# Token slots of an expert dealt over the partitions in steps of eight

### Which function is being tuned?

```python
def hier_moe(xn, w_router_group, w_router_expert, w_gate, w_up, w_down):
    t = xn.reshape(-1, D_MODEL)                       # 520 x 1024, f32
    lg = (t @ w_router_group).astype(jnp.float32)     # 4 groups
    pg = jax.nn.softmax(lg, axis=-1)
    g = jnp.argmax(lg, axis=-1)
    p_g = jnp.max(pg, axis=-1, keepdims=True)
    le = (t @ w_router_expert).reshape(-1, N_GROUPS, EXPERTS_PER_GROUP)
    le_g = jnp.einsum('nge,ng->ne', le, jax.nn.one_hot(g, N_GROUPS))
    top_v, top_i = lax.top_k(le_g, TOP_K_IN_GROUP)    # the best 2 of 8
    w_sel = jax.nn.softmax(top_v, axis=-1) * p_g
    eid = g[:, None] * EXPERTS_PER_GROUP + top_i
    combine = jnp.einsum('nk,nke->ne', w_sel, jax.nn.one_hot(eid, N_EXPERTS))
    def expert_step(acc, ew):
        wg, wu, wd, cw = ew                           # 1024x256, 1024x256, 256x1024
        h = jax.nn.silu(t @ wg) * (t @ wu)
        return acc + cw[:, None] * (h @ wd), None
    y, _ = lax.scan(expert_step, jnp.zeros(t.shape), (w_gate, w_up, w_down, combine.T))
    return y
```

### Which lines change?

The numbers that a slot is compared with are no longer 0 to 127 along the row, but a permutation of them. Column p now holds the slot that stands at partition p: within each expert's 64 partitions, slot s stands at partition s % 8 * 8 + s // 8. Slots 0 to 7 stand at partitions 0, 8, 16, ..., 56 of the expert's half, slots 8 to 15 one partition further, and so on. `holder`, which needs plain numbers in order, reads the same row through a view that undoes the permutation. The number of instructions and their shapes are otherwise the same.

```diff
-    seg["iota128"] = np.tile(p[None], (P, 1))
+    seg["slot_at"] = np.tile((p // SL * SL + p % 8 * 8 + p % SL // 8)[None], (P, 1))
...
-        iota128 = cut(rt, 1472, P)
+        slot_at = cut(rt, 1472, P)
+        in_order = slot_at.rearrange("p (h b a) -> p h a b", h=2, b=8)
...
-            cseg("iota128", iota128).then_inc(S["logc_in"], 16)
+            cseg("slot_at", slot_at).then_inc(S["logc_in"], 16)
...
-                        dve.tensor_scalar(picked[m][0:n, e * SL:(e + 1) * SL], iota128[0:n, 0:SL], place_in[0:n, m, e:e + 1],
+                        dve.tensor_scalar(picked[m][0:n, e * SL:(e + 1) * SL], slot_at[0:n, 0:SL], place_in[0:n, m, e:e + 1],
                                           rf[0:n, t:t + 1], ALU.is_equal, ALU.mult).then_inc(S["slot_ready"], 1)
...
-                        dve.tensor_scalar(in_slot[:, i, m, :], iota128, slot[:, i, m:m + 1], None, ALU.is_equal)\
+                        dve.tensor_scalar(in_slot[:, i, m, :], slot_at, slot[:, i, m:m + 1], None, ALU.is_equal)\
                             .then_inc(S["slot_ready"], 1)
...
-                        dve.tensor_scalar(holder[:, t, :], iota128, float(t * P), last_token, ALU.add, ALU.is_equal)\
+                        dve.tensor_scalar(holder[:, t, :].rearrange("p (h a b) -> p h a b", h=2, a=8), in_order,
+                                          float(t * P), last_token, ALU.add, ALU.is_equal)\
                             .then_inc(S["slot_ready"], 1)
```

### What did one profiled run look like?

How to read it: one execution, slowest core, us unless ns; L and a number is a source line. 1 busy time by engine, 2 the same in 40 slices (tenths; PEclk the granted TensorE clock), 3 DMA queues, 4 the chain that set the end, 5 groups by cost and what they waited for, 6 DMA issues and landing times.

```text
span 599.1 us, 8410 instructions
## 1 busy us (share of the span) xinstructions
PE 550.2 (92%) x2970; PEld 321.9 (54%) x2970; DVE 278.3 (46%) x694; ACT 168.1 (28%) x386; POOL 158.0 (26%) x187
## 2 busy tenths in 40 slices
PE   6999999999999988999999999999996968789994
PEld 4798799897765645554555944333332323234321
DVE  5887677978304799623458531121120111111235
ACT  7445343414302656731322210010110000000013
POOL 0488788410001098610000021111120111101003
PEclk9999999999999999999999798999997989989997
DMA  7890342579575930039905759999999999999966
GB/s 279 275 288 30 121 142 83 181 244 312 190 210 174 400 137 3 3 97 383 401 38 185 307 161 369 408 419 419 420 422 421 420 420 420 421 421 421 381 241 249
DMA packets 48215, 163.48 MB, mean 273 GB/s; under 512 B 8674, under 2 KB 22058, under 8 KB 36888
## 3 DMA queue, kind: packets, MB, share of 16 engines
q1 hardware_dynamic: 41360, 144.93, 64.1%
q0 software_dynamic: 6528, 17.01, 7.8%
q10 hardware_dynamic: 288, 1.05, 0.4%
HBM read 151.06 MB, written 19.76 MB: 285 GB/s over the span
## 4 chain that ended last, share of the span: by engine, by line
PE 48%; DMA 16%; SPq 11%; DVE 7%; POOL 3%; issue 3%; ACT 3%; DVEq 0%; POOLq 0%; ACTq 0%
PE bank L1141 10%; DMA ring<-in_w_up_dram 10%; PE bank L1065 9%; SPq L537 7%; PE bank L1168 4%; DMA x<-q_rows 3%; SPq L550 3%; DMA ring<-results 2%; PE bank L1016 2%; PE bank L930 2%; PE bank L813 2%; PE bank L835 2%; POOL ring L2213 2%; PE bank L836 2%; PE bank L840 2%
## 5 line engine op out<-in xcount | busy, mean ns | idle before, releaser
L1141 PE MATMUL bank<-ring,work 128*64 128x512 f32 x512 | 120.6, 626 | 17.7 <-DMA ring<-in_w_up_dram 17.7
L1141 PEld LDWEIGHTS bank<-ring,work 128*64 128x64 f32 x512 | 39.3, 144 | 95.5 <-issue 82.7
L1518 DVE TENSOR_TENSOR work<-work,bank 128x256 f32<-128x256 f32 x16 | 6.7, 422 | 133.7 <-ACT work L1453 133.7
L756 PE MATMUL bank<-split 128*128 128x384 f32 x192 | 66.1, 344 | 0.1
L1168 PE MATMUL bank<-ring,work 128*64 128x512 f32 x256 | 58.5, 598 | 7.6 <-ACT work L1457 7.6
L757 PE MATMUL bank<-split 128*128 128x384 f32 x192 | 64.3, 335 | 0.0
L2280 POOL DMA_INDIRECT work<-hn_rows,tbl x15 | 15.2, 1016 | 106.5 <-PE bank L1151 91.2
L1065 PE MATMUL bank<-ring 128*128 128x512 f32 x96 | 42.9, 596 | 0.0
L1453 ACT ACTIVATE work<-bank 128x256 f32<-128x256 f32 x16 | 6.2, 384 | 129.7 <-PE bank L1141 129.7
L2288 POOL DMA_INDIRECT results<-work,tbl x15 | 15.0, 1001 | 98.8 <-DVE work L2058 98.8
L2213 POOL TENSOR_TENSOR ring<-ring 128x192 f32<-128x192 f32 (+1 forms) x40 | 38.8, 989 | 8.0 <-DVEq L1613 6.8
(11 more groups left out here) (281 smaller groups left out, 878.9 us busy)
## 6 DMA issues: line engine op xcount, KB each, us to landing
ring<-in_w_down_dram SPq DMA_DIRECT2D x32, 1024.0 KB, 25.0
ring<-in_w_gate_dram SPq DMA_DIRECT2D x28, 1024.0 KB
ring<-in_w_up_dram SPq DMA_DIRECT2D x28, 1024.0 KB
ring<-in_w_in_dram SPq DMA_DIRECT2D x7, 1536.0 KB, 11.3
results<-work POOLq DMA_DIRECT2D x1, 4160.0 KB, 24.5
x<-in_x_prompt_dram SPq DMA_DIRECT2D x8, 512.0 KB, 15.8
ring<-in_w_out_dram SPq DMA_DIRECT2D x2, 2048.0 KB
ring<-in_w_gate_dram SPq DMA_DIRECT2D x8, 512.0 KB, 22.3
```

Source lines behind the costliest of these rows:

```text
L756: pe.matmul(bank[n % 3][:, 0:CW], xT_high[:, k, cols], w_high[c][:, k, :], start=(k == 0), stop=False)
L1141: last = pe.matmul(bank[2][64 * h:64 * h + 64, :], xgT[:, k, 64 * h:64 * h + 64], gate_up[s][h][:, :, k, :], start=(k == 0), stop=(k == KD ...
L1518: return dve.tensor_tensor(out, a, b, op)
```

### How long did it take before?

| what | value |
|---|---|
| time of the kernel, median of 3 | 596.83 us (594.62 to 599.33) |
| the profiled execution's span | 599.1 us |
| PE busy | 550.2 us (92%) |
| DVE busy | 278.3 us (46%) |
| ACT busy | 168.1 us (28%) |
| POOL busy | 158.0 us (26%) |
| read from and written to memory | 151.06 MB, 19.76 MB |
| gathers (L2280), scatters (L2288) | 15 and 15 |

### What did the forecast say?

The prediction took the DMA engines, saturated by expert weights, to bound the expert phase. Evening their load was worth up to 5.4 us, taken as 5 us, with perhaps 1 us on the last scatter: 591.8 us, range 586.5 to 597.0.

### What happened to the run time?

The edit cost 1.6% of the run time.

The changed kernel takes 607.03 us (605.84 to 609.12), the kernel before 597.34 us beside it: a ratio of 1.0165, 95% interval 1.0124 to 1.0206. It is slower, by some 10 us. The profiled execution's span is 604.8 us.

What follows compares the result with a forecast made beforehand.

Steps and rivals of the forecast that it cites:

- the DMA engines to bound the expert phase: Expert phase, 375 to 554 us: DMA share 1.01 to 1.02 at 420 GB/s, TensorE waiting 17.7 us for weights.
- the slowest, that is the busiest, engine to set the time: Weights of each expert pair: complete only when the slowest DMA engine is; evened out, pair 14 starts up to 5.4 us earlier.
- if a DMA engine serves eight neighbouring partitions: Gathers and scatters: engines of the first blocks move about 8 rows per pair and direction, those of the last nearly none.
- The forecast of 5 us less: Start of pair 14 and the chain behind it: up to 5.4 us earlier, taken as 5 us for other causes of unevenness.
- The main case: Expert phase: engines serve blocks of eight partitions, so the new slot order evens their load and saves 5 us.
- 5.4 us ahead of the slowest: At pair 14's start, 554.58 us: 2.3 MB had been moved ahead of the slowest engine, 5.4 us at 420 GB/s.
- The rival that the prediction named: Gathers and scatters: rows go to engines modulo sixteen, even before, on eight engines after; 602 us; slower was given 0.06.
- the last scatter to become 1 us shorter: Last scatter, at 568.88 us (6.89 us): with half the rows per engine it may lose 1 us.
- The five compares: Compares rebuilt with a four-dimensional view: they lie under matmuls and add nothing to the path.

### Why was the prediction wrong?

The main cause is this: the change makes the load of the DMA engines uneven, where the order before was nearly even already. The kernel took 607.03 us instead of 597.34. Weights and token rows go through the same sixteen DMA engines, these are the bound of the expert phase, and a pair's weights are complete only when the busiest engine has brought its share. How the rows fall on the engines was varied by four other orders of the slots. Of three groupings that were counted (this one, partition modulo sixteen, and blocks of eight neighbours) the time followed one alone: four neighbouring partitions and the four that lie 32 further on, within each half of 64. Orders that are even under it (first slots at the even partitions, or dealt over groups of four) took 595.05 and 595.87 us; one that is uneven under it but nearly even when counted modulo sixteen (159 rows on the busiest engine, 144 before the change) took 608.73 us, as slow as the change. The Trainium skill, page "DMA: Bandwidth & Descriptors", section "The descriptor swizzle", gives this grouping as engine = 8 * (partition >> 6) + ((partition >> 2) & 7) for a transfer over 128 partitions. The six orders of the slots that were run, the order before and the change among them, agree with it (140 to 156 rows of 4 KB on the busiest engine: 595 to 598 us; 234 to 240 rows: 607 to 609 us), for indirect transfers from which rows are left out. They leave one other grouping of this kind standing, in which an engine serves partitions such as 0, 1, 8, 9, 32, 33, 40 and 41.

In steps of eight, an expert's first 32 slots stand at partitions whose number modulo 8 is 0 to 3. Those are the even groups of four only. So of the eight engines that serve an expert's half, every second moves up to 8 rows in a transfer, and the ones between nearly none; before, slots 0 to 31 gave each of the eight 4 rows. With the token counts of the inputs the busiest engine has 234 rows in all after the change and 156 before; the mean over the engines is 122.

Point by point:

- The prediction took the DMA engines to bound the expert phase, and that was right. In the changed kernel pairs 7 to 13 all wait for weights, and the whole loss lies there: from the start of pair 0 to that of pair 14 it took 216.5 us instead of 206.8 us.
- It took the slowest, that is the busiest, engine to set the time, and that was right. With only the second expert of each pair dealt in steps of eight the kernel took 608.7 us, the full loss with half of the rows moved.
- The step that failed was the condition "if a DMA engine serves eight neighbouring partitions". The forecast of 5 us less stood on it, and its sign turned with it: under the grouping that the runs support, the busiest engine got 78 rows more, and 9.7 us were lost. The main case assumed a grouping that no row had shown.
- The prediction had read from the trace before that the DMA engines on average were 5.4 us ahead of the slowest when pair 14 started, from the bytes that still moved behind it. It took this for the unevenness that blocks of eight give. The number fits the unevenness that the plain order has under the grouping of fours: 156 - 122 = 34 rows of 4 KB, 139 KB, at 26.3 GB/s per engine (420 GB/s over 16) 5.3 us. By the count, that unevenness comes from experts with less or more than 32 tokens. That the two numbers are one thing is argued and not shown.
- The same number spoke against the guess ahead of time. Under blocks of eight the busiest engine would have had 240 rows, 118 above the mean: a lead of 18 us and not 5.4. The engines with almost no rows should have run out of work too, while the trace had a DMA share of 1.01 from 525 to 554 us. After the change the share in that stretch was 0.95. In 18 us that begin some 3 us after the start of pair 13 it was 0.86 at 317 GB/s, and before the change 1.02 at 416 GB/s.
- The size of the loss: once TensorE waits for weights, a pair takes 16.3 us before the change (pairs 8 to 14) and 17.1 us after it (pairs 7 to 14). The difference of 0.8 us is what the bytes ask for: 78 more rows of 4 KB in 15 pairs are 5.2 rows each, 0.8 us at 26.3 GB/s. Over all 15 pairs that is 12.1 us, and 9.7 us were measured between pair 0 and pair 14, since pairs 1 to 6 wait in neither kernel; the three places of the ring can hide the drift at first, which was not tested by a run. With rows of 1 KB instead of 4 KB the same two orders differ by 4.3 us in the median and by 3.2 us between pair 0 and pair 14 of one trace each (3.0 us by the bytes). So the loss falls with the bytes of the rows; their number and places, which stayed, do not make all of it. With short rows TensorE waits for weights only from pair 10 on, which may hide a part. (Their packets became fewer with the bytes, so these two are not told apart.)
- TensorE's clock was no term of the sum. Of the 9.7 us, waits before the matmuls that open a pair are 5.3 us, and 4.3 us more went into the 32 matmuls themselves, which take 7.09 us at 2.4 GHz and 8.4 to 9.9 us where the clock is granted at 1.2 GHz at first (0.53 from 440.20 to 443.60 us), behind waits of 2.2 us and more. As the pace of 17.1 us is met by the bytes alone, the slower matmuls seem to fill time in which the next weights were awaited anyway; no run holds the clock fixed to show it.
- The rival that the prediction named, rows dealt to the engines modulo sixteen, foretold the right side and 602 us, about half of the loss. That was luck, for its grouping is wrong as well: with the first slots at the even partitions it asks for 236 rows on the busiest engine against 144 before, and that kernel was not slower than the one before (595.05 us).
- The prediction allowed the last scatter to become 1 us shorter. It did not: it landed after 7.06 us, and before the change after 6.89 us. The five compares that read the row through the permuted view take 328 ns each instead of 281, under matmuls, as forecast.

What an even deal is really worth: dealt over groups of four, the kernel took 0.9957 of the time before (0.9929 to 0.9984), some 2.5 us less. Counting gave 16 rows less on the busiest engine, 2.5 us. With the first slots at the even partitions, 8 rows less, it took 0.9966 (0.9935 to 0.9997), so the runs do not order the two. One thing is open: no row of the traces names the engine that moved a packet. What serves a group of partitions is taken to be a DMA engine; something else with the same grouping would give the same times.

### What carries over to other kernels?

When transfers skip rows beside a saturated stream of weights, add up the rows of each DMA engine under the grouping of partitions in fours; in these kernels the busiest one set the pace, with the mean the same in all. Look at the DMA share while another engine waits for data. A share that falls below 1.0 there, as 0.86 here, points to an uneven load. A share of 1.0 does not clear it: the changed kernel had 1.01 from 457 to 485 us, where it was already losing 0.8 us per pair, and only the rate, 414 GB/s against 422, was a little lower. A gain that hangs on a mapping that no row shows needs that mapping tested against a number at hand, here the lead of 5.4 us against the 18 us that the guess asked for.

### What did the runs show of the hardware?

- The times of six slot orders fit an assignment of partitions to DMA engines in groups of four, repeated after 32, with the halves of 64 apart, also for indirect transfers with rows left out. Leaving rows out of one group does not move work from the others to it: with 234 rows on the busiest engine and 8 on the idlest the kernel took 607.03 us, with 140 and 102 it took 595.87 us.
- The time from pair 0 to pair 14 goes with the rows of the busiest engine: with 140, 148 and 156 rows 204.9, 205.9 and 206.8 us, with 234 rows 216.5 and 216.7 us, with 240 rows 216.9 us. Between the two groups that is some 0.12 us for each row of 4 KB. These are single traces; the steps of 1 us inside a group are not shown, as the executions of one kernel differ by some 7 us (593.87 to 601.26 before the change) and the medians of the first two kernels, 595.87 and 595.05 us, stand the other way round.
- The landing time of a single gather hardly tells of it: a median of 8.4 us before and 8.6 us after, with up to twice as many rows on the busiest engines.
